# End of the expert layers split by token tile: the dense tile is normed and multiplied by the next two weight blocks before the last gathered pairs are added

## The diff under test

- The expert layer no longer folds its last two sums ahead of the last half step of `back`. After `back`, the first token tile is turned into rows, added to the residual and normed, and multiplied by the next section's weight blocks 0 and 1 (`tile_columns`).
- The second sum is folded before that. The third sum is folded, and the second tile turned into rows, in the middle of block 1 of the first tile (`last_rows`), which waits for all 104 pairs. Then the second tile is normed and multiplied by blocks 0 and 1.
- VectorE and ScalarE take the last four pairs (`LAST_PAIRS`) only after the first tile's norm.
- The gathers are paced by later steps: the last by step 63 and not 60, with 1.22 and not 1.15 steps between two.
- The next section's blocks are loaded under other conditions: block 0 at once, block 1 after step 62, block 2 after step 64 and 102 pairs.
- In the second hybrid layer the work that was interleaved with blocks 1 to 6 (the attention levels and what follows) is interleaved with blocks 2 to 6. The transposed dense result lies at another address.

```diff
@@ -64,12 +64,13 @@
 MOVE_AT = 2 * 4
-LAST_GATHER_AT = 60
+LAST_GATHER_AT = 63
 WIDE, NARROW = 4, 4
...
 LATE_ROWS_AT = 48
+LAST_PAIRS = GBUF
 LATE_ROWS_PAIR = 70
...
@@ -128,7 +129,7 @@
-    return LAST_GATHER_AT - (TILES - 1 - j) * 115 // 100
+    return LAST_GATHER_AT - (TILES - 1 - j) * 122 // 100
...
@@ -245,7 +246,7 @@
         HACT = arena[:, 0:NKEYS * DT_TOK].rearrange("p (n t) -> p n t", t=DT_TOK)
-        OT = arena[:, 0:KD * DT_TOK].rearrange("p (k t) -> p k t", t=DT_TOK)
+        OT = arena[:, 8192:8192 + KD * DT_TOK].rearrange("p (k t) -> p k t", t=DT_TOK)
         at4 = Places(HALF * DT_TOK)
...
@@ -455,11 +456,12 @@
                 sp.wait_ge(S["late_gated"], NKEYS - 1 - CUT[0])
-                sp.wait_ge(S["pair_added"], TILES - GBUF)
-                for b in range(SLOTS):
-                    if b:
-                        sp.wait_ge(S["step_used"], PAIRS // 2 - 4 + 2 * b)
-                    block(l + 1, b, ahead)
+                block(l + 1, 0, ahead)
+                sp.wait_ge(S["step_used"], PAIRS // 2 - 2)
+                block(l + 1, 1, ahead)
+                sp.wait_ge(S["step_used"], PAIRS // 2)
+                sp.wait_ge(S["pair_added"], TILES - 2)
+                block(l + 1, 2, ahead)
...
@@ -603,6 +605,20 @@
+            def tile_columns(b, count, tt, between={}):
+
+                w = blk(b)
+                for j in range(4):
+                    for k in range(KD):
+                        if b == 0 and j == 0 and k % 4 == 0:
+                            pe.wait_ge(S["norm_hidden"], 4 * count + 2 * tt + k // 4 + 1)
+                        last = mm(bank[4 + 2 * (b % 2) + j // 2][:, (j % 2) * T + tt * P:(j % 2) * T + (tt + 1) * P],
+                                  w[:, k, j * P:(j + 1) * P], HT[:, k, tt * P:(tt + 1) * P], start=k == 0, stop=k == KD - 1)
+                    if tt and j % 2:
+                        last.then_inc(S["proj_done"], 1)
+                    if j in between:
+                        between[j]()
+
             def columns_by_tile(b, count):
...
@@ -810,19 +827,27 @@
-                columns(0, between=hidden_last(0))
                 if l == 0:
+                    columns(0, between=hidden_last(0))
...
                        arena[0:NUM_BUCKETS + 1, 31700:31700 + 384], start=True, stop=True).then_inc(bias_product, 1)
-                columns(1, between={(2, 6): lambda: level(0)})
-                columns(2, tiles=3, small=SH, between={(1, 3): lambda: level(1), (2, 0): lambda: level(2), (2, 3): lambda: level(3),
-                                                       (2, 6): lambda: level(4), (3, 2): lambda: level(5), (3, 5): lambda: level(6)})
-                rows(3, HT, between={(0, 0): lambda: level(7), (0, 3): lambda: level(8)})
-                rows(4, HT, between={(0, 1): hgrn_product, (0, 4): ssm_groups, (1, 6): ssm_small})
-                rows(5, HT, between={(0, 4): ssm_rows})
-                rows(6, HT, between={(0, 2): ssm_product, (1, 2): qk_turn})
+                    columns(1, between={(2, 6): lambda: level(0)})
+                    columns(2, tiles=3, small=SH, between={(1, 3): lambda: level(1), (2, 0): lambda: level(2), (2, 3): lambda: level(3),
+                                                           (2, 6): lambda: level(4), (3, 2): lambda: level(5), (3, 5): lambda: level(6)})
+                    rows(3, HT, between={(0, 0): lambda: level(7), (0, 3): lambda: level(8)})
+                    rows(4, HT, between={(0, 1): hgrn_product, (0, 4): ssm_groups, (1, 6): ssm_small})
+                    rows(5, HT, between={(0, 4): ssm_rows})
+                    rows(6, HT, between={(0, 2): ssm_product, (1, 2): qk_turn})
+                else:
+                    columns(2, tiles=3, small=SH, between={(0, 6): lambda: level(0), (3, 3): lambda: level(1)})
+                    rows(3, HT, between={(0, 0): lambda: level(2), (0, 1): lambda: level(3), (0, 3): lambda: level(4), (0, 4): lambda: level(5),
+                                         (0, 6): lambda: level(6), (1, 0): lambda: level(7), (1, 3): lambda: level(8)})
+                    rows(4, HT, between={(1, 1): hgrn_product, (1, 4): ssm_groups})
+                    rows(5, HT, between={(0, 6): ssm_small, (1, 4): ssm_rows})
+                    rows(6, HT, between={(1, 2): ssm_product, (1, 4): qk_turn})
+
                 def mix_turn_hgrn():
...
@@ -997,12 +1022,6 @@
                             mm(bank[2 + q][GT0 - P:P, :], fold[:, 0:64], ACC[:, 0, q * 512:(q + 1) * 512], start=True, stop=True)
-                    if s == NKEYS - 2:
-
-                        pe.wait_ge(S["pair_added"], TILES)
-                        for q in range(2):
-                            mm(bank[2 + q][GT1 - P:GT0 - P, :], fold[:, 64:96], ACC[:, 1, q * 512:(q + 1) * 512], start=True, stop=True)
-                            mm(bank[2 + q][0:GT1 - P, :], fold[:, 96:128], ACC[:, 2, q * 512:(q + 1) * 512], start=True, stop=True)
                     if s == LATE_ROWS_AT + 24:
...
@@ -1015,9 +1034,28 @@
                 last.then_inc(S["back_turned"], 1)
-                for k in range(KD):
-                    last = turn(bank[2 + k // 4][0:DT_TOK - P, (k % 4) * P:(k % 4 + 1) * P], OT[:, k, P:DT_TOK])
-                last.then_inc(S["back_turned"], 1)
+
+                def last_rows():
+
+                    pe.wait_ge(S["pair_added"], TILES)
+                    for q in range(2):
+                        mm(bank[2 + q][0:GT1 - P, :], fold[:, 96:128], ACC[:, 2, q * 512:(q + 1) * 512], start=True, stop=True)
+                    for k in range(KD):
+                        last = turn(bank[2 + k // 4][0:DT_TOK - P, (k % 4) * P:(k % 4 + 1) * P], OT[:, k, P:DT_TOK])
+                    last.then_inc(S["back_turned"], 1)
+
+                pe.wait_ge(S["pair_added"], TILES0 + TILES1)
+                for q in range(2):
+                    mm(bank[2 + q][GT1 - P:GT0 - P, :], fold[:, 64:96], ACC[:, 1, q * 512:(q + 1) * 512], start=True, stop=True)
+                for _ in range(12):
+                    mm(bank[5][:, 0:P], ident[:], ident[:], start=True, stop=True)
+                section[0] = l + 1
+                norm_tile(0, 0)
+                tile_columns(0, 0, 0)
+                tile_columns(1, 0, 0, between={1: last_rows})
+                norm_tile(0, 1)
+                for b in range(2):
+                    tile_columns(b, 0, 1)
...
@@ -1026,10 +1064,7 @@
-            norm(0, 5)
-            columns(0, between=hidden_last(0))
-            for b in (1, 2):
-                columns(b)
+            columns(2)
             w = blk(3)
...
@@ -1489,7 +1527,7 @@
                         j += 1
-                while j < TILES:
+                while j < TILES - LAST_PAIRS:
                     if j == LATE_ROWS_PAIR:
...
@@ -1507,6 +1545,11 @@
                         S["down_copied"], 1)
+                norm_tile(0, 0, S["stream_added"])
+                for j in range(TILES - LAST_PAIRS, TILES):
+                    pair(j)
+                root_ahead()
+                norm_tile(0, 1, S["stream_added"])
...
@@ -2156,17 +2198,26 @@
                         tiles(1)
-                tiles(TILES - j)
-                weigh(TILES - 1)
+                tiles(TILES - LAST_PAIRS - j)
+                weigh(TILES - LAST_PAIRS - 1)
                 dve.wait_ge(S["down_done"], 1)
...
                         S["down_copied"], 1)
+                next_weights = pcols[:, l + 1, 0:8] if l + 1 < DEPTH else rcol[:, 0:8]
                 for tt in range(TT):
...
                                         ALU.add).then_inc(S["stream_added"], 1)
+                    norm_rows(0, tt)
+                    turned_out(0, tt, next_weights)
+                    if tt == 0:
+                        for n in range(TILES - LAST_PAIRS, TILES):
+                            dot(n)
+                            if n > TILES - LAST_PAIRS:
+                                weigh(n - 1)
+                        weigh(TILES - 1)
...
```

More of the change, by code:

```diff
@@ L680, in hybrid @@
                 subk = subks[:, l, :]
-                norm(0, 5 if l else None)
+                if l == 0:
+                    norm(0, None)
                 def level(lv):
@@ L1297, in _, with norm_tile @@
             A = nc.scalar.activation
+            def norm_tile(count, tt, added=None):
+                for c in range(2):
+                    if added is None:
+                        act.wait_ge(rows_loaded[tt], 16)
+                    else:
+                        act.wait_ge(added, 2 * tt + c + 1)
+                    A(JUNK[:, tt, c * 512:(c + 1) * 512], X[:, tt, c * 512:(c + 1) * 512], ACT.Square,
+                      accum_out=SST[:, 16 + 2 * tt + c:17 + 2 * tt + c]).then_inc(S["norm_squares"], 1)
+                act.wait_ge(S["norm_mean"], count * TT + tt + 1)
+                A(SST[:, 4 + tt:5 + tt], SST[:, 2 + tt:3 + tt], ACT.Sqrt).then_inc(S["norm_root"], 1)
             def norm(count, added=None):
                 for tt in range(TT):
```

(7 more changed lines are left out.)

## The program it belongs to

```python
def rms_norm(x, w):
    xf = x.astype(jnp.float32)
    xf = xf * lax.rsqrt(jnp.mean(xf * xf, axis=-1, keepdims=True) + NORM_EPS)
    return (xf * w.astype(jnp.float32)).astype(x.dtype)

def peer_ffn(x, w_query, sub_keys, down, up):
    ...
    idx = jnp.take_along_axis(cand_i, pos, axis=-1)
    gate = jax.nn.softmax(top_s, axis=-1)

    def expert_block(args):
        xb, ib, gb = args
        a = jnp.einsum('thkd,td->thk', down[ib], xb).astype(jnp.float32)
        c = (gb * jax.nn.gelu(a)).astype(up.dtype)
        return jnp.einsum('thk,thkd->td', c, up[ib]).astype(x.dtype)
    ...

def hybrid_layer(x, attn_norm_w, w_in, ...):
    u = rms_norm(x, attn_norm_w) @ w_in
    ...
    x = x + (mix @ w_out).astype(x.dtype)
    x = x + peer_ffn(rms_norm(x, ffn_norm_w), peer_w_query, peer_sub_keys, peer_down, peer_up)
    return x
```

## The kernel as it stood

| | before |
|---|---|
| time, median of 3 runs | 2400.24 us (2398.53 to 2401.07) |
| the profiled execution's own time | 2395.74 us |
| its span in the profile | 2393.9 us |
| TensorE busy (matmul) | 2307.2 us, 96% |
| VectorE busy | 1376.7 us, 58% |
| ScalarE busy | 543.3 us, 23% |
| chain that ended last: TensorE / DMA / VectorE | 81% / 15% / 3% |
| DMA over the span | 642.31 MB, mean 268 GB/s; 409 to 421 GB/s in most slices of the two expert layers |
| granted TensorE clock | 0.993 |

### One profiled run, no edit

The page is one execution under the profiler, slowest core; times in us unless marked ns, Lnnn a source line. Parts: engine busy times, 40 slices in busy tenths (PEclk is TensorE's granted clock), DMA queues, the critical chain, the costliest instruction groups (busy, mean ns, idle before and its releaser), DMA issues.

```text
span 2393.9 us, 35976 instructions
## 1 busy us (share of the span) xinstructions
PE 2307.2 (96%) x14370; PEld 1942.6 (81%) x14370; DVE 1376.7 (58%) x2948; ACT 543.3 (23%) x1763; POOL 329.5 (14%) x390
## 2 busy tenths in 40 slices
PE   9999999998999899999999989998999999999998
PEld 7558999998888775599999989888866668776665
DVE  5745898984444467368889744444463332464333
ACT  2122225530110122322355301001210001451001
POOL 0000133541211100011245312111000000000000
PEclk9999999999999999999999999999999999999999
DMA  6213999999999933059999999999335333303441
GB/s 235 106 71 146 364 381 419 416 409 421 420 420 421 380 115 132 36 198 365 389 419 417 412 420 415 405 421 376 139 143 211 151 130 119 128 36 155 162 175 53
DMA packets 88324, 642.31 MB, mean 268 GB/s; under 512 B 11947, under 2 KB 14546, under 8 KB 15710
## 3 DMA queue, kind: packets, MB, share of 16 engines
q1 hardware_dynamic: 55676, 420.85, 44.3%
q0 software_dynamic: 31488, 218.34, 22.3%
q10 hardware_dynamic: 994, 0.82, 0.1%
HBM read 638.69 MB, written 1.06 MB: 267 GB/s over the span
## 4 chain that ended last, share of the span: by engine, by line
PE 81%; DMA 15%; DVE 3%; issue 1%; ACT 1%; SPq 0%; DVEq 0%; PEldq 0%; POOLq 0%
PE bank L935 22%; DMA weight_ring<-in_experts 12%; PE bank L957 10%; PE bank L628 8%; PE bank L599 8%; PE bank L662 8%; PE bank L564 4%; PE bank L946 3%; PE bank L854 2%; DMA arena<-in_expert_rows,choice_by_pair 2%; PE bank L615 2%; PE bank L518 2%; PE bank L1137 1%; PE bank L588 1%; PE bank L644 1%
## 5 line engine op out<-in xcount | busy, mean ns | idle before, releaser
L957 PE MATMUL bank<-arena,weight_ring 128*128 128x152 f32 x4096 | 551.6, 295 | 41.0 <-DMA weight_ring<-in_experts 41.0
L957 PEld LDWEIGHTS bank<-arena,weight_ring 128*128 128x128 f32 x4096 | 534.0, 190 | 62.2 <-DMA weight_ring<-in_experts 32.7
L935 PE MATMUL bank<-hidden_T,weight_ring 128*128 128x152 f32 x4096 | 544.5, 293 | 0.0
L935 PEld LDWEIGHTS bank<-hidden_T,weight_ring 128*128 128x128 f32 x4096 | 533.1, 190 | 0.9
L1979 DVE CUSTOM_DVE_ANT_0 arena<-arena 128x1024 f32<-128x1024 f32 x208 | 257.6, 1239 | 346.7 <-DMA arena<-in_expert_rows,choice_by_pair 345.7
L1262 POOL DMA_INDIRECT arena<-in_expert_rows,choice_by_pair x208 | 210.7, 1013 | 827.7 <-DVE arena L1992 562.6
L1992 DVE SCALAR_TENSOR_TENSOR arena<-arena,pair_weights 128x1024 f32<-128x1024 f32 x202 | 260.3, 1289 | 14.5 <-ACT pair_weights L1456 14.2
L599 PE MATMUL bank<-hidden_T,weight_ring 128*128 128x256 f32 (+1 forms) x832 | 187.9, 384 | 5.5 <-DMA weight_ring<-in_dense_h 3.0
L599 PEld LDWEIGHTS bank<-hidden_T,weight_ring 128*128 128x128 f32 (+1 forms) x832 | 153.6, 187 | 33.1 <-issue 5.8
L1454 ACT ACTIVATE pair_weights<-pair_dots 128x1 f32<-128x1 f32 x208 | 41.7, 200 | 529.0 <-DVE pair_dots L1979 529.0
L662 PE MATMUL bank<-arena 128*128 128x512 f32 x352 | 161.5, 592 | 0.0
(11 more groups left out here) (375 smaller groups left out, 2599.8 us busy)
## 6 DMA issues: line engine op xcount, KB each, us to landing
weight_ring<-in_experts SPq DMA_DIRECT2D x256, 1024.0 KB, 10.5
weight_ring<-in_dense_h SPq DMA_DIRECT2D x22, 2048.0 KB, 8.0
weight_ring<-in_mlp SPq DMA_DIRECT2D x32, 1024.0 KB, 6.8
arena<-in_mlp SPq DMA_DIRECT2D x32, 1024.0 KB, 6.9
weight_ring<-in_dense_nsa SPq DMA_DIRECT2D x9, 2048.0 KB, 7.8
weight_ring<-in_dense_rg SPq DMA_DIRECT2D x7, 2048.0 KB, 8.0
arena<-in_expert_rows,choice_by_pair POOLq DMA_INDIRECT x208, 11.5
arena<-distance_bias_scratch SPq DMA_DIRECT2D x2, 768.0 KB, 6.6
```

What stands on the lines that cost most here:

```text
L935: last = mm(bank[s % 3][:, 0:DT_TOK], w[:, k * P:(k + 1) * P], HT[:, k, 0:DT_TOK], start=k == 0, stop=k == KD - 1)
L957: last = mm(bank[4 + k // 2][:, (k % 2) * DT_TOK:(k % 2 + 1) * DT_TOK], w[:, k * P:(k + 1) * P], HACT[:, s, :], start=s == 0 and k % 2 == ...
```

## Forecast, written ahead of the run

The prediction had TensorE waiting for the last gathered pairs and expert weights. Net gains of 4.5 and 0.5 us from the order give 5, plus 10 for pacing, minus 3 for slack: 12 us, 2388 us; slower case about 2406, no range.

## Measured

Run time went down by 0.75%.

| | before | after |
|---|---|---|
| time, median | 2399.39 us (2397.20 to 2401.07) | 2382.16 us (2374.57 to 2386.57) |
| ratio | | 0.9925, 95% interval 0.9910 to 0.9939 |
| span of the profiled execution | 2393.9 us | 2372.7 us |
| TensorE / VectorE busy | 2307.2 / 1376.7 us | 2304.7 / 1377.7 us |
| chain: TensorE / DMA / VectorE | 81% / 15% / 3% | 85% / 11% / 2% |

The change makes the kernel 0.75% faster: 17 us by the medians, 18 us by the ratio. The profiled execution after, 2374.57 us, is the fastest of its four.

A forecast was written before the change was run, and what follows sets the result against it.

The forecast's parts named there:

- The hold of the last half step: End of `back` in both expert layers: without the wait for the last pairs, it ends 8.3 and 4.3 us sooner.
- The longer way from the end of `back` to the end of the second block: After `back` in each expert layer: both blocks take about 41.5 us, 3.8 us more than the 37.7 before.
- The later pacing: Expert weights before `back` ends: two or three 1 MB gathers move behind the last weights, giving back 5 us per layer.
- The shorter slack of the attention levels: Second hybrid layer: block 0 completes some 10 us later relative to `back`, leaving VectorE's level chain less slack; 3 us lost.
- The strongest way to slower: Weights come no sooner and late block 0 puts the hybrid layer's VectorE chain in charge, losing 10 us: about 2406 us.

## Review

### Why the prediction was right

The forecast was 2388 us, 12 us faster; 2382 us were measured, 17 us faster by the medians and 18 by the ratio. The mechanism was right, and the main cause is this. `back` is the second half of an expert layer's dense work; its weights and the gathered pairs come over the same DMA. In the old order TensorE stopped just ahead of the last half step of `back` until the last gathered pair was added; from the end of the half step before it, the end of `back` took 10.62 and 6.64 us. The new order puts the first token tile's norm and two half weight blocks into that time, which leaves 2.18 and 2.19 us, and so the gathers may also come later and leave the DMA to the weights, which brings 10.5 us more in the two layers. With the old pacing kept, the new order alone took 2389.02 us against 2400.12 before (11 us by the medians; 9 by the ratio of 0.9962, interval 6 to 12.5). With the last four pairs moved back ahead of the first tile's norm, and nothing else changed, the kernel took 2411.77 us, 0.57% slower than before and 29.6 us above the changed one.

- **The hold of the last half step, forecast 8.3 and 4.3 us.** From the end of the last-but-one half step to the end of `back` it took 10.62 and 6.64 us before, and 2.18 and 2.19 us after: 8.44 and 4.45 us gained. Right.
- **The longer way from the end of `back` to the end of the second block, forecast 41.5 us, a loss of 3.8** (the terms as listed add up to 41.0). It measured 41.4 us in both layers, a loss of 3.6 and 3.4. The four pairs were added by 840.00 and TensorE asked for them at 840.88, without a wait. Right.
- **The later pacing, forecast 5 us per layer.** Right in size: between the kernel with the new order and the old pacing and the changed kernel, which differ in the pacing alone, `back` up to its last-but-one half step shrank from 297.23 to 291.50 us and from 297.18 to 292.45, 10.5 us in all. Against the kernel before it shrank by 5.75 and 8.71 us. The 4 us more lie in the second layer of the profile before (301.16 us there, 297.25 in its first layer). Much of them arises in the middle of `back`, at a granted clock of 0.89 and 0.93 from 1520 to 1540 us and at 395 to 410 GB/s from 1530 to 1600, well ahead of what the new order moves; what set them off is not known.
- **The shorter slack of the attention levels, forecast as 3 us lost.** This term was wrong; the forecast had no row for it. From the end of `back` to the long run of expert steps in the next expert layer the kernel took 233.86 us before (834.37 to 1068.23) and 237.64 after (821.83 to 1059.47): 3.8 us more, all but 0.2 us of which is the longer way itself.
- **The strongest way to slower** had the sooner weights fail and the late first block put VectorE in charge. Neither happened. What makes it slower is the pacing without the order: the old order with only the new pacing took 2408.89 us against 2400.12, because the folds then waited for a still later pair (the last half step's stage grew to 22.65 and 21.37 us).

With the measured terms the sum is 5.9 us for the order, 10.5 for the pacing and 0.2 lost in the levels: some 16 us and not 12. So the forecast was too low mainly by the 3 us that were not lost.

The gain is not a sum of two: the order alone is worth 9 to 11 us, the pacing alone costs 9 to 10, and both together bring 17 to 18. Moving gathers later only helped once something else was ready to run while they landed.

The profile's span fell by 21.2 us, more than the median. Some 4 us of that are the longer second `back` of the profile before, told above. About 3.1 us come late in the last attention section, whose own code the change leaves as it was: the two profiles are 18.16 us apart at 1996.03 and 1977.87 and 21.23 us apart at 2160.03 and 2138.80 on the same pieces of the chain. Between these places TensorE's granted clock was 0.97 before and 0.99 after. It need not be chance: the stretch from the start of that section's first weight block to the last of its output products (`out_part`) took 188.0 us before and 188.1 with the new pacing alone, and 185.3, 183.5 and 183.6 in the three kernels with the new order (one profile each), while TensorE's work behind it took 210.5 us in all five. Why the clock falls less there is open.

The first expert layer begins `back` 1.65 us later after the change. That delay is there before the layer's expert steps (its last projection piece of 12.28 us starts at 210.44 and not 208.66), in code that both kernels share, and it too goes with the clock: from 10 to 20 us the granted clock was 0.83 in the profile after and 1.00 before. The old order with the new pacing alone begins 1.4 us later, at 0.93 from 100 to 150 us where the kernel before had 0.97; the new order with the old pacing shows both, and 3.25 us. So it is no cost of the new order.

In every stretch of `back`, whatever the order, the 16 DMA engines were busy throughout and moved 417 to 421 GB/s. In the new order the packets on the gather queue add up to 58.2 MB in the stretch to the last-but-one half step with the old pacing and to 55.6 MB with the new, in both layers: 2.6 MB less, two and a half gathers, which at 420 GB/s are 6.2 us; the stretch became 5.7 and 4.7 us shorter. The Trainium skill, "HBM Reference", section "Specifications (TRN2)", says that a core streaming alone gets about 425 GB/s, bounded by its DMA engines; the trace agrees, with 417 to 421 GB/s here.

### What to carry to other kernels

When two streams share a saturated DMA and both have to land before the end, find work that needs only one of them and put it behind that stream's end; then push the other stream later. Do it in this order: here, pacing the gathers later while a consumer still waited for them at the end made the wait longer (the kernel took 2408.89 us in place of 2400.12). An engine that serves both (here VectorE) must take the first result before it goes back to the late stream; with VectorE taking the last four pairs first, TensorE stood still for 17 us at the end of each layer and the kernel took 2411.77 us.

### What the runs showed of the hardware

TensorE's granted clock fell in the longer of these waits at the end of a stage, and the work right after paid for it. Before the change, 5.15 us of standing still in the first layer (mean granted clock 0.93) were followed by folds at a mean granted clock of 0.57, between the two levels of 1.2 and 2.4 GHz; in the second layer, 2.47 us of standing still (1.00) were followed by the same folds at 1.00. First the folds in the kernel before, first and second layer; under them, in the kernel with the last pairs taken ahead of the norm, 17.04 us of standing still and the work after it:

```profile
828.90:832.04 3.14, 3.14 (x8) 0.57 0.51 217
...
1659.27:1661.11 1.84, 1.84 (x9) 1.00 0.94 401
```

```profile
822.06:839.10 17.04, 0.00 (x1) 0.58 0.84 333
839.10:849.10 10.00, 9.54 (x44) 0.70 0.20 83
```

The eight records of folds took 3.14 us after the long wait and 1.84 us after the short one. The changed kernel keeps TensorE in work through that stretch, in part with the matmuls of the identity, and its granted clock there is 1.00. In the kernel before the clock is back at 1.00 in the 12.17 us behind the slow folds. The Trainium skill, "TensorE: Matmul & The Clock Gate", Part 1, says that the default state is throttled and activity releases the throttle; these rows agree. The forecast did not name the clock, but it read its 8.3 us of hold from these rows, so the 1.3 us that the slow folds cost are in them.
